# Gate/up matrix of an expert: one 4 MB transfer into two neighbouring slots in place of two of 2 MB

## The edit

An expert's gate/up matrix is laid out with eight consecutive width rows on a partition (32 KB in one run) in place of two groups of four (16 KB each), and comes as one transfer of 4 MB into the first two of the expert's three slots. The transfer waits for what the second of its slots waited for (`up_done`, and the first loads for the waits of both), and both halves of `up` wait for its landing. The gain of the norm and the columns that the gather reads follow the new order of rows: the gather's stationary operand is now read with a step of eight elements instead of four.

```diff
-        gu_v = [expert_w_gu[l].rearrange("e (i p k) n -> p e i (k n)", i=2, p=P) for l in range(2)]
+        gu_v = [expert_w_gu[l].rearrange("e (p k) n -> p e (k n)", p=P) for l in range(2)]
         def unit_source(l, e, i):
-            return gu_v[l][:, bass.ds(e, 1), i, :] if i < 2 else dn_v[l][:, bass.ds(e, 1), :]
+            return (dn_v if i else gu_v)[l][:, bass.ds(e, 1), :]
+
+        def unit_place(s, i):
+            v = ring[:, s, :] if i else ring[:, s:s + 2, :].rearrange("p s n -> p (s n)")
+            return v.rearrange("p (e n) -> p e n", e=1)
...
             def expert_unit(l, e, j, i):
                 s = unit_slot(l, j, i)
-                sp.dma_start(ring[:, s, :].rearrange("p (e n) -> p e n", e=1), unit_source(l, e, i)).then_inc(landed[s], 16)
+                sp.dma_start(unit_place(s, i), unit_source(l, e, i)).then_inc(landed[s], 16)
...
-                    expert_unit(l, u // 3, u // 3, u % 3)
-                freed = (ss.up_half, ss.up_done, ss.down_done)
+                    if u % 3:
+                        expert_unit(l, u // 3, u // 3, 0 if u % 3 == 1 else 2)
+                freed = {0: ss.up_done, 2: ss.down_done}
...
                     for j in range(3):
-                        for i in range(3):
+                        for i in (0, 2):
                             sp.wait_ge(freed[i], g * 3 + (j + 1))
                             expert_unit(l, g * 3 + (3 + j), j, i)
...
             def rows_of(t, k):
-                return XN[:, t, :].rearrange("q (i p k) -> q i k p", i=2, k=4)[:, k // 4, k % 4, :]
+                return XN[:, t, :].rearrange("q (p k) -> q k p", k=KC)[:, k, :]
...
-                       (landed[s0], unit_count(l, j6, 0, third)), (landed[s1], unit_count(l, j6, 1, third)), before)
+                       (landed[s0], unit_count(l, j6, 0, third)), (landed[s0], unit_count(l, j6, 0, third)), before)
```

More of the change, by code:

```diff
@@ L300, in trunk @@
         for u in range(3 * NE):
-            used[(u + ROT[0]) % NS] += 1
+            if u % 3 != 1:
+                used[(u + ROT[0]) % NS] += 1
         B_UNITS = {}
@@ L398, in _ @@
             for l in range(2):
-                sp.dma_start(ffn_gain[:, l, :].rearrange("p (i k) -> p i k", i=2),
-                             ffn_norm_g[l].rearrange("(i p k) -> p i k", i=2, p=P)).then_inc(lam_landed, 16)
+                sp.dma_start(ffn_gain[:, l, :], ffn_norm_g[l].rearrange("(p k) -> p k", p=P)).then_inc(lam_landed, 16)
             sp.wait_ge(qf_psum, 1)
@@ L439, in expert_layer @@
                         with sp.Fori(0, NE) as e:
-                            for i in range(3):
+                            for i in (0, 2):
                                 sp.wait_ge(xs.combined, r * NE + e + 1)
-                                sp.dma_start(ring[:, i, :].rearrange("p (e n) -> p e n", e=1),
-                                             unit_source(l, e, i)).then_inc(more_landed[l], 16)
+                                sp.dma_start(unit_place(i, i), unit_source(l, e, i)).then_inc(more_landed[l], 16)
                     sp.wait_ge(xs.combined, (ROUNDS - 1) * NE + 1)
@@ L913, in expert_layer @@
                             n = r * NE + e
-                            landed_all = (more_landed[l], n * 48 + 48)
+                            landed_all = (more_landed[l], n * 32 + 32)
                             pe.wait_ge(xs.dispatch_built, n + 1)
```

## The program it belongs to

```python
def hier_moe(h, wg, bg, we, be, w_gu, w_down):       # w_gu (32, 1024, 1024), w_down (32, 512, 1024)
    ...
    def expert(acc, inp):
        wgu, wd, g = inp
        a, u = jnp.split(t @ wgu, 2, axis=-1)
        y = (jax.nn.silu(a) * u) @ wd
        return acc + g[:, None].astype(y.dtype) * y, None

    out, _ = lax.scan(expert, jnp.zeros_like(t), (w_gu, w_down, gates.T))

for layer in range(DEPTH):                            # DEPTH = 2
    h = h + (hgrn2_mixer(...) if layer == 0 else diff_attention(...))
    h = h + hier_moe(rmsnorm(h, ffn_norm_g[layer]), ...)
return rmsnorm(h, final_norm_g)
```

## Baseline

| | |
|---|---|
| median of 3 runs | 1244.41 us (1244.22 to 1247.25) |
| the profiled execution: its time, its span | 1242.61 us, 1240.9 us |
| PE, PE weight loads, DVE, ACT, POOL busy | 81%, 54%, 23%, 20%, 7% |
| DMA | 444.36 MB, mean 358 GB/s; 428 GB/s in most of both expert stages |
| chain that ended last | DMA 54% (gate/up transfers alone 50%), PE 36%, DVE 6%, ACT 3% |
| gate/up transfers | 128 of 2048 KB, 40.5 us from issue to landing (median) |
| down transfers | 64 of 2048 KB, 38.6 us from issue to landing (median) |
| TensorE waiting for gate/up, before L806 | 169.9 us |

### One profiled run, no edit

How to read it: one execution, slowest core, us unless ns; L and a number is a source line. 1 busy time by engine, 2 the same in 40 slices (tenths; PEclk the granted TensorE clock), 3 DMA queues, 4 the chain that set the end, 5 groups by cost and what they waited for, 6 DMA issues and landing times.

```text
span 1240.9 us, 22401 instructions
## 1 busy us (share of the span) xinstructions
PE 1003.4 (81%) x9785; PEld 669.4 (54%) x9785; DVE 288.7 (23%) x579; ACT 248.8 (20%) x580; POOL 87.4 (7%) x231
## 2 busy tenths in 40 slices
PE   7999999997778787687679868999778787777765
PEld 6978657654444354444369656666345354444432
DVE  3586531110000000000066864311001000000001
ACT  3563122110001011010054542211001001010001
POOL 1020201000000000000010000100000000000000
PEclk9999699998998898889989988999998889898898
DMA  9534557999999999999995363799999999999996
GB/s 344 181 131 192 229 235 298 428 428 427 429 428 428 428 429 429 426 427 427 427 389 190 107 256 136 270 396 424 429 430 427 428 429 429 427 429 428 425 427 277
DMA packets 50636, 444.36 MB, mean 358 GB/s; under 512 B 8794, under 2 KB 8980, under 8 KB 26004
## 3 DMA queue, kind: packets, MB, share of 16 engines
q1 hardware_dynamic: 50580, 443.54, 86.3%
HBM read 442.48 MB, written 1.05 MB: 357 GB/s over the span
## 4 chain that ended last, share of the span: by engine, by line
DMA 54%; PE 36%; DVE 6%; ACT 3%; issue 1%; POOL 0%; SPq 0%; POOLq 0%; DVEq 0%; ACTq 0%
DMA ring<-in_expert_w_gu_dram 50%; PE PS L639 11%; PE PS L806 8%; PE PS L782 5%; DMA ring<-in_expert_w_down_dram 3%; PE PS L821 3%; PE PS L581 2%; PE PS L833 2%; PE PS L672 1%; DVE ring L1722 1%; PE PS L730 1%; DVE ring_rounded L1434 1%; PE PS L595 1%; PE PS L739 0%; DVE ring L370 0%
## 5 line engine op out<-in xcount | busy, mean ns | idle before, releaser
L806 PE MATMUL PS<-ring,WK 128*32 128x256 f32 x4096 | 286.9, 431 | 169.9 <-DMA ring<-in_expert_w_gu_dram 169.9
L806 PEld LDWEIGHTS PS<-ring,WK 128*32 128x32 f32 x4096 | 137.6, 121 | 306.2 <-DMA ring<-in_expert_w_gu_dram 203.3
L782 PE MATMUL PS<-WK,XN 128*128 128x96 f32 x704 | 180.3, 404 | 10.5 <-ACT WK L1233 8.9
L1605 DVE TENSOR_TENSOR WK<-WK,PS 128x128 f32<-128x128 f32 x64 | 18.4, 287 | 711.5 <-ACT WK L1239 711.5
L782 PEld LDWEIGHTS PS<-WK,XN 128*128 128x128 f32 x704 | 170.7, 327 | 23.2 <-ACT WK L1233 13.6
L821 PE MATMUL PS<-ring,WK 128*32 128x256 f32 x2048 | 137.1, 413 | 1.1 <-DMA ring<-in_expert_w_down_dram 1.1
L833 PE MATMUL PS<-XT,WK 32*128 32x256 f32 x1024 | 100.5, 465 | 6.7 <-ACT XT L1243 1.0
L1233 ACT ACTIVATE WK<-PS,ffn_gain 128x96 f32<-128x96 f32 x176 | 50.3, 337 | 268.8 <-PE PS L782 268.8
L507 POOL TENSOR_TENSOR WK<-WK 128x96 f32<-128x96 f32 x176 | 54.6, 347 | 695.1 <-PE PS L813 678.3
L1239 ACT ACTIVATE WK<-PS 128x128 f32<-128x128 f32 x64 | 17.7, 277 | 418.7 <-PE PS L806 418.7
L821 PEld LDWEIGHTS PS<-ring,WK 128*32 128x32 f32 x2048 | 64.1, 117 | 48.4 <-issue 13.3
(11 more groups left out here) (224 smaller groups left out, 750.2 us busy)
## 6 DMA issues: line engine op xcount, KB each, us to landing
ring<-in_expert_w_gu_dram SPq DMA_DIRECT2D x128, 2048.0 KB, 40.5
ring<-in_expert_w_down_dram SPq DMA_DIRECT2D x64, 2048.0 KB, 38.6
ring<-in_a_w_in_dram SPq DMA_DIRECT2D x8, 2048.0 KB, 15.3
ring<-in_w_kv_dram SPq DMA_DIRECT2D x4, 2048.0 KB, 21.0
ring<-in_a_w_out_dram SPq DMA_DIRECT2D x2, 2048.0 KB, 7.9
ring<-in_b_w_q_dram SPq DMA_DIRECT2D x2, 2048.0 KB, 31.3
ring<-in_b_w_out_dram SPq DMA_DIRECT2D x2, 2048.0 KB, 8.0
H<-in_x_dram SPq DMA_DIRECT2D x2, 512.0 KB, 4.0
```

The source lines that it names most:

```text
L782: last = mm(PS[:, bank, j * width:(j + 1) * width], rows_of(t, k), pd[:, t], start=(t == 0), stop=(t == TB - 1))
L806: last = mm(PS[CAP * q:CAP * (q + 1), B_GU, 0:2 * FL].rearrange("p (a f) -> p a f", a=2), xe(k), cw[:, :, q, :], start=(k == 0), stop=(k = ...
```

## Forecast, written ahead of the run

Both expert stages were taken as bound by the weight stream at 428 GB/s. Start 4.4 plus end 3.2 minus rate 4 gave +3.6 us, less a little for overlapping starts: 1247.5 us, range 1241 to 1253.

## On the chip

Run time went up by 0.53%.

| | kernel before | changed kernel |
|---|---|---|
| median of 6 runs each, taken together | 1245.83 us (1241.94 to 1247.78) | 1252.88 us (1248.80 to 1254.31) |
| ratio | | 1.0053, interval 1.0029 to 1.0078 |
| profiled execution: time, span | 1242.61, 1240.9 us | 1248.80, 1247.0 us |
| mean granted TensorE clock | 0.914 | 0.880 |

The changed kernel is slower by 0.5%. In a second series beside the kernel before it gave 1.0044 (1.0025 to 1.0063).

A forecast was written before the change was run, and what follows sets the result against it.

The forecast's parts named there:

- the three parts: Expert stages of both layers: start 4.4 us and end 3.2 us later, rate 4 us back; sum +3.6 us.
- The rate: Experts' gate/up stream: a 32 KB run takes 1.215 us, 0.7% less than two of 612 ns; 4 us back.
- The start: Start of each layer's expert stream: first refill waits for all of up, 2.2 us later, 4.4 us in all.
- The end: End of each expert stage: all of up follows the last landing; down starts 1.6 us later, 3.2 in all.
- The strongest way to slower: Expert stream: larger runs bring no rate, 428 GB/s being the memory's limit; 1252 us; slower as a whole had 0.40.

## Review

### Why the time rose, and where the prediction was right or wrong

The main cause: the merged transfer moved the two ends of the weight stream, not its middle. The stream of each layer starts only when all of the first expert's up is done, and after its last gate/up landing a whole up is still to be done. With only the first refill and the last expert of each layer put back to two transfers of 2 MB, and the other 60 gate/up matrices left at 4 MB, the kernel took 1240.8 us, 0.9981 of the kernel before; with all 64 at 4 MB it took 1252.9 and 1252.4 us in two series (1.0053 and 1.0044). In the traces the change cost 7.6 us at the starts of the two layers and 4.6 us at their ends, and the stream between them gave back 4.4 us. TensorE's lower mean clock is not what costs in the middle: it was 0.883 in the 1240.8 us kernel too.

- **The outcome.** The forecast was 1247.5 us in 1241 to 1253, 3.1 us over the kernel before, with no clear change (within 0.3%) as the likeliest and 0.40 for slower. It came out at 1252.88 us, 0.5% slower, 7.0 us between the medians. The range held it by 0.1 us; the likeliest case did not come. The sum of the three parts was expected at +3.6 us and was +7.8 us in the traces. The terms that were sized too small are those of the starts and of the ends.
- **The rate: right, in size too.** The estimate drew a line through 85 ns for 2 KB and 612 ns for 16 KB per DMA engine, found a fixed 9 ns for each run, and expected 4 us back. Three experts landed in 43.83 us instead of 44.04, and the two streams took 4.4 us less. With the same single transfer of 4 MB in runs of 16 KB the interval was 44.05 us, so it is the run and not the count of transfers. This gain is shown in the traces; in the time it did not stand out, as that kernel measured 1.0051 (1.0031 to 1.0072), no slower than the changed one. The Trainium skill, "DMA: Bandwidth & Descriptors", section "Bandwidth", advises transfers of 1 MB and more (1 MB at 78% of the peak, 16 MB at 97%, on GpSimd's path); in this case's full queue, going from 2 to 4 MB a transfer gave nothing (44.05 us), and only the longer runs gave 0.5%.
- **The start: right in kind, too small in layer 1.** Expected were 2.2 us in each layer, since the first refill waits for the end of up and not of its half. Layer 0 gave 2.5 us, layer 1 5.1 us. Most of what was missing, 2.5 us, is TensorE's clock: in layer 1 the two halves of that up took 3.60 + 3.23 us at granted clocks of 0.51 and 0.58 instead of 2.41 + 1.93 us at 0.78 and 1.00. In both kernels TensorE was busy for only 0.7 of the 3 us ahead of the gather there. Before, the clock then was at the lower level (0.50, 1.2 GHz) from 1.6 to 5.0 us behind the start of the gather; after, from 0.6 to 7.5 us and again from 10.9 to 14.3 us. The step that failed is that up would run after the change as it ran before it.
- **The end: right in kind, too small in layer 1.** Expected was 1.6 us in each layer, with 5.4 us of up after the landing and 1.1 us from there to down. Layer 0 gave just 1.6 us, by two errors that cancel: up took 4.9 us, and from its end to down it was 1.7 us. The 1.1 us is not the activation; 1.14 us is how long TensorE waited for down's weights in the kernel before, where the way from up to the end of the work ahead of down took 1.8 us. Layer 1 gave 2.9 us: up took 6.1 us and the way to down 1.75 us. The clock was 0.50 for the first 4.8 us of that up, after 4.3 us without a matmul, and 0.94 in its last 1.2 us. Before, the first half of up ran while the second half's weights were on their way, so its slow matmuls (3.49 us) cost nothing. The Trainium skill, "TensorE: Matmul & The Clock Gate", section "What's actually happening", says that the idle array is the throttled one and that activity lifts it; this up agrees. Not every wait was followed by it, though: with only the last expert of each layer in halves, its second half ran 1.93 us at a clock of 1.00 after a wait of 2.97 us.
- **The strongest way to slower: the time was right, the reason was not.** It held that larger runs bring no rate, for 1252 us. The rate came (4.4 us), and the starts and ends took 4.6 us more than expected. That the time came out at 1252.9 us is luck for this rival.
- **What stays open.** The slow second half of up in layer 1 stood in all six profiles of kernels with the new order of rows, in that with the order alone too, and in neither of the two with the old order, one of which had the single transfers. That points to the order and not to the transfer. But the old order's single transfers had the same slow second half in layer 0 (3.24 us), and the order alone measured 0.9999 (0.9979 to 1.0020) in time. So the 2.5 us are shown in the traces; that the order of rows causes them is not shown, and what in it could was not tried. The kernel before has one profile only, so how often its own up is slow there is not known either. Nor is it known why the two mixers, which are the same in all kernels, differ by up to 4 us from profile to profile.

### What to carry to other kernels

When a stream of transfers is the bound, coarser transfers change three things: the rate, the moment the first one may go, and the work left after the last one. The first is read from packets and landings (here about 9 ns saved on a DMA engine for each run of 16 KB joined to another, 0.5% of the rate), the other two from the timelines of the first refill and of the last landing, and each is paid once in every stage. Keep the fine pieces for the first and the last transfer and the large runs for the middle: here that turned 1.0053 into 0.9981, whose interval (0.9961 to 1.0000) just reaches no gain over the kernel before.

### What the runs showed of the hardware that was not expected

- Merging the waits lowered TensorE's mean clock from 0.91 to 0.88 in every kernel with single transfers, and its busy time rose (1003.4 to 1028.5 us) at the same number of matmuls; yet the fastest kernel ran at 0.883. In a stage bound by the stream the slower matmuls hide, except after its last landing and ahead of its first refill.
- The gather's stationary operand read with a step of eight elements of 4 bytes instead of four costs next to nothing: 4.10 us instead of 4.02 for 16 matmuls at 1.2 GHz, 1.91 instead of 1.88 us for eight at 2.4 GHz, each with its weight loads. The clock costs the gather as little: in layer 0 of the kernel before, 16 of its matmuls took 4.02 us at a granted clock of 0.50 and 3.98 us at 1.00, while 32 matmuls of up took 3.29 us at 0.56 and 1.93 us at 1.00.
- A straight line through the rates of runs of 2 and of 16 KB foretold that of 32 KB: 0.07 us for an expert expected, (44.04 - 43.83) / 3 = 0.07 us measured.
